# Last residual block: the second token half's products behind the first head's queries, and the first eight ids ahead of the other eight

**Profiler page.** How to read it: one execution, slowest core, us unless ns; L and a number is a source line. 1 busy time by engine, 2 the same in 40 slices (tenths; PEclk the granted TensorE clock), 3 DMA queues, 4 the chain that set the end, 5 groups by cost and what they waited for, 6 DMA issues and landing times.

```text
span 3301.0 us, 37648 instructions
## 1 busy us (share of the span) xinstructions
PE 2902.0 (88%) x14041; PEld 2377.5 (72%) x14041; DVE 2587.1 (78%) x3912; ACT 1715.0 (52%) x2799; POOL 638.6 (19%) x536
## 2 busy tenths in 40 slices
PE   8999999999999999999999999997655341269998
PEld 7998998888888888888888888872212241257776
DVE  7786767776456878787556676689998899999998
ACT  6554555664444555555444674222434588645444
POOL 1000000000000000000000000375545333346664
PEclk9999999999999999999999999999788555589999
DMA  7555555555555555556556557999999999989998
GB/s 240 161 148 158 163 164 167 179 168 200 191 178 186 184 191 191 184 192 200 192 190 229 161 173 247 323 415 417 408 422 408 418 427 417 420 323 398 398 391 321
DMA packets 424909, 870.12 MB, mean 264 GB/s; under 512 B 18615, under 2 KB 248920, under 8 KB 391192
## 3 DMA queue, kind: packets, MB, share of 16 engines
q1 hardware_dynamic: 347776, 454.20, 41.3%
q0 software_dynamic: 75936, 413.17, 30.9%
q10 hardware_dynamic: 1016, 0.35, 0.0%
HBM read 865.56 MB, written 2.10 MB: 263 GB/s over the span
## 4 chain that ended last, share of the span: by engine, by line
PE 73%; DVE 11%; DMA 8%; issue 4%; POOL 2%; ACT 2%; DVEq 0%; SPq 0%; ACTq 0%; POOLq 0%
PE W L1794 15%; PE W L1845 12%; PE W L1847 12%; PE W L1846 12%; PE W L1791 8%; PE W L2012 6%; DMA Ub<-in_peer_u,ids 4%; DVE Ub L3192 4%; DMA Vx<-in_peer_v,vid 3%; DVE X L3250 2%; PE T L2008 2%; PE M L1898 2%; PE M L1984 1%; POOL Ub L3349 1%; PE W L1749 1%
## 5 line engine op out<-in xcount | busy, mean ns | idle before, releaser
L2740 DVE TENSOR_TENSOR wl<-raw,wh 128x1024 fp32r<-128x1024 f32 (+1 forms) x720 | 850.5, 1186 | 556.6 <-ACT wh L2150 554.9
L2150 ACT ACTIVATE wh<-raw 128x1024 fp32r<-128x1024 f32 (+1 forms) x720 | 740.7, 1031 | 887.0 <-PE W L1847 573.1
L1794 PE MATMUL W<-u,wh 128*128 128x512 f32 x2176 | 674.9, 395 | 1.5 <-DVE u L2702 0.8
L3192 DVE CUSTOM_DVE_ANT_0 Ub<-Ub,W 128x2048 f32<-128x2048 f32 x226 | 511.9, 2284 | 27.0 <-DMA Ub<-in_peer_u,ids 19.6
L1791 PEld LDWEIGHTS W<-u,wl 128*128 128x128 f32 x2176 | 396.1, 188 | 87.6 <-issue 0.7
L1845 PE MATMUL W<-wh,u 128*128 128x512 f32 (+1 forms) x1152 | 436.1, 379 | 1.2 <-DVE u L3101 1.0
L1847 PE MATMUL W<-wh,u 128*128 128x512 f32 (+1 forms) x1152 | 427.9, 371 | 0.0
L1846 PE MATMUL W<-wl,u 128*128 128x512 f32 (+1 forms) x1152 | 427.4, 371 | 0.0
L1791 PE MATMUL W<-u,wl 128*128 128x256 f32 x2176 | 422.2, 280 | 0.3 <-DVE u L2702 0.3
L1984 PE MATMUL M<-Vx,diag 128*128 128x512 f32 x416 | 223.4, 689 | 138.7 <-DMA Vx<-in_peer_v,vid 103.9
L1794 PEld LDWEIGHTS W<-u,wh 128*128 128x128 f32 x2176 | 336.0, 189 | 7.2 <-DVE wl L2740 1.0
(11 more groups left out here) (404 smaller groups left out, 4593.4 us busy)
## 6 DMA issues: line engine op xcount, KB each, us to landing
raw<-in_w_in SPq DMA_DIRECT2D x128, 1024.0 KB, 5.2
raw<-in_w_up SPq DMA_DIRECT2D x88, 1024.0 KB, 4.9
Vr<-in_peer_v SPq DMA_DIRECT2D x128, 512.0 KB, 6.4
raw<-in_w_down SPq DMA_DIRECT2D x44, 1024.0 KB, 5.0
raw<-in_w_in SPq DMA_DIRECT2D x144, 256.0 KB, 3.4
raw<-in_w_out SPq DMA_DIRECT2D x32, 1024.0 KB, 5.0
raw<-in_w_proj_a SPq DMA_DIRECT2D x16, 1024.0 KB, 5.0
Wb<-in_peer_w_q SPq DMA_DIRECT2D x16, 1024.0 KB, 9.1
```

What stands on the lines that cost most here:

```text
L1794: return q.matmul(pr[h][:, :], H[:, k, col(h)], u[:, k0 + k, :, :].rearrange("p a t -> p (a t)"), start=first, stop=last)
L2150: q.activation(wh[:, s % NS, 0:b.half], r, ACT.Copy).then_inc(s_hi, 1)
L2740: q.tensor_tensor(wl[:, s % NS, 0:b.half], r, wh[:, s % NS, 0:b.half].bitcast(F32), SUB).then_inc(s_lo, 1)
L3192: q.tensor_tensor_reduce(U[:, :], U[:, :], inputs[:, :], 1.0, 0.0, MUL, ADD, dots[t][:, k:k + 1]).then_inc(s_dot, 1)
```

**Old kernel.**

| what | value |
|---|---|
| median of three runs | 3307.88 us |
| profiled execution's own time | 3303.16 us |
| span of the profile | 3301.0 us |
| TensorE busy | 2902.0 us, 88% |
| VectorE busy | 2587.1 us, 78% |
| ScalarE busy | 1715.0 us, 52% |
| GpSimd busy | 638.6 us, 19% |
| mean granted TensorE clock | 0.932 |
| DMA, mean | 264 GB/s |
| chain that ended last | PE 73%, DVE 11%, DMA 8%, issue 4% |

**Task.**

```python
def second_block(...):
    ...
    h = h + jnp.concatenate([a_out, b_out], axis=-1) @ w_out[l]
    h = h + peer(rms_norm(h, ffn_norm_g[l]), peer_w_q[l], peer_sub_keys[l], peer_u[l], peer_v[l])

def peer(x, w_q, sub_keys, expert_u, expert_v):
    q = (x @ w_q).reshape(B, S, PEER_HEADS, 2, PEER_HALF)          # 8 heads, 2 x 128
    s = jnp.einsum('bshpk,hpnk->bshpn', q, sub_keys)
    top_s, top_i = lax.top_k(s, PEER_TOPK)                         # 16 of 128 on each side
    cand_s = (top_s[..., 0, :, None] + top_s[..., 1, None, :]).reshape(...)   # 256 pairs
    cand_i = (top_i[..., 0, :, None] * PEER_KEYS + top_i[..., 1, None, :]).reshape(...)
    best_s, pos = lax.top_k(cand_s, PEER_TOPK)                     # 16 of the 256
    ids = jnp.take_along_axis(cand_i, pos, axis=-1)
    g = jax.nn.softmax(best_s, axis=-1)
    ...
        u = jnp.take(expert_u, it, axis=0)                         # 128 rows of 2048 per token
        act = jax.nn.gelu(jnp.einsum('td,tkd->tk', xt, u)) * gt
        v = jnp.take(expert_v, it, axis=0)
        return jnp.einsum('tk,tkd->td', act, v)
```

**Patch.** Of the last residual block the first four sub-blocks stay as they were. For the other four only the first token half is multiplied (`half` with t = 0), added and turned (`turn_half`), then come the first head's queries of that half, and only then the second half's products of the four sub-blocks (`last_half`), its addition and turning and its queries. A sub-block counts as taken once its second half is done. The statistics of X are taken per half. Of the first head's 16 ids the best eight are selected and sent to GpSimd first (`first_pairs`), the others after. The loads of `Wb` and the other waits of the gathers are as before. In the planner, the landing time of the first chunks of `Wb` is counted from the end of the first half's products.

```diff
         c = s // 2
         if c not in self.landed:
             i = c - self.split_subs // 2
-            end = self.taken[self.split_subs - 1]
+            end = self.stream_end
             if i < NW:
                 self.landed[c] = end + 3.0 * max(0, i - 7)
...
+    def stream_last(self):
+
+        n = self.next_block
+        b = self.blocks[n]
+        self.until(lambda: self.pair_free[n % 2])
+        for s in range(b.first, b.end):
+            self.convert_upto(s + 1 + LOOK)
+            self.pump()
+            turned = [("turned", b.src, kk // 2) for kk in range(self.subs[s][1], self.subs[s][1] + b.kc // 2)]
+            self.until(lambda: self.when(*turned))
+            t = max([self.lo[s] + 0.1] + [self.ready[x] for x in turned])
+            if s == b.first:
+                t = max(t, self.pair_free[n % 2])
+            for part in range(2):
+                if part:
+                    self.pump()
+                if s < b.end - NS:
+                    self.taken[s] = self.put("PE", 1.36, t, "sub", s, part)
+                else:
+                    self.stream_end = self.put("PE", 0.68, t, "half", s, part, 0)
+        self.pair_free[n % 2] = None
+        self.next_block += 1
+        self.until(lambda: self.when("x1"))
+        t = self.put("DVE", 1.4, self.stream_end, "out", n, 0)
+        self.start((0, n), self.turn_half(0, t))
+
+    def last_half(self):
+
+        n = self.next_block - 1
+        b = self.blocks[n]
+        for s in range(b.end - NS, b.end):
+            for part in range(2):
+                self.pump()
+                self.taken[s] = self.put("PE", 0.68, 0.0, "half", s, part, 1)
+        t = self.pair_free[n % 2] = self.put("DVE", 1.4, self.clock["PE"], "out", n, 1)
+        self.done(("out", "res", 2, 3), t)
+        self.start((0, n), self.turn_half(1, t))
+
+    def turn_half(self, t, ready):
+        bank = (self.M0, self.M1)[t]
+        x = yield "PE", lambda: None if self.ranks.get(("turn", 5), 0) < 6 else self.free(ready, bank)
+        self.in_order("turn half", t)
+        self.uH[t] = (bank.name, bank.take(2))
+        x = self.put("PE", 0.5, x, "turn_half", t)
+        bank.free = self.done(("turned half", t), self.put("DVE", 0.4, self.put("ACT", 0.4, x)))
+        if t:
+            for k in (6, 7):
+                self.done(("turned", "u5", k), bank.free)
...
-    def peer(self):
-        t = yield "DVE", lambda: self.when(("turned", "u5", 6), ("turned", "u5", 7))
-        t = self.done("peer", self.put("DVE", 1.8, t, "peer"))
+    def peer(self, half):
+        t = yield "DVE", lambda: self.when(("turned half", half))
+        self.in_order("peer", half)
+        t = self.done(("peer", half), self.put("DVE", 0.9, t, "peer", half))
         self.put("ACT", 0.4, t)
+        if half:
+            self.done("peer", t)
+            return
         for j in range(4):
             yield "DVE", lambda: t
             self.done(("xn", 0, j), self.put("DVE", 0.7, t, "xn", 0, j))
...
+                self.last_half()
                 self.until(lambda: self.free(0.0, self.T0, self.T1))
                 self.first = self.T0.take(1), self.T1.take(1)
             for k0 in range(0, 16, 2):
-                self.until(lambda: self.when(("turned", "u5", k0 // 2)))
+                turned = ("turned", "u5", k0 // 2) if k0 < 12 else ("turned half", t)
+                self.until(lambda: self.when(turned))
                 self.pump()
                 s = b.first + k0 // 4
-                ready = max(self.loaded(s), self.when(("turned", "u5", k0 // 2)), self.pair_free[n % 2] if t == 0 else 0.0)
+                ready = max(self.loaded(s), self.when(turned), self.pair_free[n % 2] if t == 0 else 0.0)
                 self.taken[s] = self.put("PE", 4 * 0.224, ready, "first", t, k0)
...
-        yield "ACT", lambda: None if self.when("peer") is None else x
+        yield "ACT", lambda: None if self.when(("peer", t)) is None else x
...
-        self.put("DVE", 2.4, r, "top_pairs", t, h)
+        if t == h == 0:
+            self.done("first ids", self.put("DVE", 2.7, r, "first_pairs"))
+        self.put("DVE", 2.4 if t or h else 1.3, r, "top_pairs", t, h)
         yield "DVE", lambda: self.clock["DVE"] if step(2) else None
-        self.done(("ids", t, h), self.put("DVE", 3.1, r, "top_ids", t, h))
...
         for n in range(128):
-            t = yield "DVE", lambda: None if self.when(("ids", 0, n // 16)) is None else self.u_free(n)
-            self.get_u(n, max(t, self.when(("ids", 0, n // 16))))
+            ids = "first ids" if n < 8 else ("ids", 0, n // 16)
+            t = yield "DVE", lambda: None if self.when(ids) is None else self.u_free(n)
+            self.get_u(n, max(t, self.when(ids)))
...
-        for n in range(4):
+        for n in range(3):
             self.stream(("res", 2, n))
             if n == 0:
                 self.add("peer_loads")
                 self.start((1, 0), self.turn_keys())
-        self.start((0, 1000), self.peer())
+        self.stream_last()
+        for half in range(2):
+            self.start((0, 1000 + half), self.peer(half))
...
+            def turn_half(t):
+                name, before = plan.uH[t]
+                added = plan.at["res", 2, 3]
+                e.wait_ge(s_bank[name], before)
+                e.wait_ge(s_pair[added % 2], plan.pair[added] + t + 1)
+                for i in range(4):
+                    m = q.transpose(banks[name][:, col(i)], turn_from[5][:, t, col(12 + i)], ident[:, :])
+                m.then_inc(s_uT, 1)
+
+            def operand_ready(b, kk, halves=(0, 1)):
+                if b.src == "u5" and kk >= 12:
+                    for t in halves:
+                        name, before = plan.uH[t]
+                        e.wait_ge(s_bank[name], before + 2)
...
-                    operand_ready(b, kk)
+                    operand_ready(b, kk, (t,))
...
+            def half(s, part, t):
+                b, k0, _, _ = subs[s]
+                o = pairs[blocks.index(b) % 2][t][:, 0:b.n]
+                H = wh[:, s % NS, 0:b.half].rearrange("p (k n) -> p k n", n=b.n)
+                L = wl[:, s % NS, 0:b.half].rearrange("p (k n) -> p k n", n=b.n)
+                e.wait_ge(s_lo, s + 1)
+                for k in range(part * b.kc // 4, (part + 1) * b.kc // 4):
+                    operand_ready(b, k0 + k)
+                    xh, xl = operands(b, k0 + k)
+                    q.matmul(o, xh[:, col(t)], H[:, k, :], start=False, stop=False)
+                    q.matmul(o, xh[:, col(t)], L[:, k, :], start=False, stop=False)
+                    i = q.matmul(o, xl[:, col(t)], H[:, k, :], start=False, stop=s == b.end - 1 and k == b.kc // 2 - 1)
+                if t and part:
+                    i.then_inc(s_taken, 1)
+                elif part and s == b.end - 1:
+                    i.then_inc(s_first, 1)
...
+            def turn_half(t):
+                name, before = plan.uH[t]
+                gain, g0 = turn_gain[5]
+                e.wait_ge(s_uT, turned_at(5, 10) + t + 1)
+                e.wait_ge(s_kept, 3)
+                for i in range(2):
+                    m = q.activation(u5[:, 12 + i, col(t)], banks[name][:, col(i)], ACT.Copy, scale=gain[:, g0 + 12 + i:g0 + 13 + i])
+                m.then_inc(s_bank[name], 1)
...
-            def peer():
-                root(10, ms)
-                root(11, ms)
+            def peer(t):
+                root(10 + t, ms)
...
-                    e.wait_ge(s_first, 1)
+                    e.wait_ge(s_first, 2)
...
-                e.wait_ge(s_rstd, 12)
+                e.wait_ge(s_rstd, 11 + t)
...
+            def turn_half(t):
+                name, before = plan.uH[t]
+                gain, g0 = turn_gain[5]
+                e.wait_ge(s_bank[name], before + 1)
+                e.wait_ge(s_kept, 3)
+                for i in range(2, 4):
+                    m = q.tensor_scalar(u5[:, 12 + i, col(t)], banks[name][:, col(i)], gain[:, g0 + 12 + i:g0 + 13 + i], None, MUL)
+                m.then_inc(s_bank[name], 1)
...
-                    e.wait_ge(s_taken, b.end)
-                    for i in range(2):
+                    if half == (0,):
+                        e.wait_ge(s_first, 1)
+                    else:
+                        e.wait_ge(s_taken, b.end)
+                    for i in half or range(2):
...
-                    for i in range(2 if m == 2 else 0):
+                    for i in (half or range(2)) if m == 2 else ():
                         e.wait_ge(s_pair[n % 2], plan.pair[n] + i + 1)
                         stats(i, j, X[:, i, CK[j]])
...
-            def peer():
-                for t in range(2):
-                    mean_square(t)
-                for t in range(2):
-                    inverse(10 + t)
+            def peer(t):
+                mean_square(t)
+                inverse(10 + t)
 
             def xn_part(p, j):
                 e.wait_ge(s_g2, 16)
-                e.wait_ge(s_rstd, 12)
```

(95 more changed lines are left out.)

**Estimate beforehand.** The prediction took the tail to be bound by DMA bytes, with gathers setting the pace; 4 us gained at the gathers against about 3 us given back made 3306.5 us, range 3299 to 3312.

**After the run.** Change in run time: +0.24%.

The changed kernel takes 3314.81 us (median of 14 runs, 3309.53 to 3320.08) against 3306.82 us for the kernel before (14 runs). The ratio is 1.0024, 95% interval 1.0017 to 1.0031: about 8 us slower, clear of the measurement's noise. The profiled execution has a span of 3309.6 us against 3301.0.

The account below looks back on a forecast made before the run.

Parts of the forecast that it names:

- TensorE's sum of work is unchanged, so that still ends near 2098.5: Head 0's second half on TensorE, which the first two gathers also wait for, was to end near 2098.5 as before.
- the first gather gain 4 us: First U gather on GpSimd: moves earlier by about 4 us, not 7, since it also waits for head 0's second half.
- now fall into VectorE's search: On VectorE, some 2 us of the second half's addition and statistics land in the search; ids near 2097 instead of 2102.9.
- The third gather, said not to move: The third U gather waits for head 1's products, which were said not to move.
- The late loads: Query weights wait 8 to 10 us longer; DMA loses some 7 us around 2082 to 2089, wins back idle share around 2100.
- some 3 us given back: Cost side of the sum: about 3 us given back, against 4 us gained at the gathers.
- The tail bound by bytes: In mid-tail the gathers set the pace, DMA engines at 1.01 and 416 GB/s; DMA time lost and won back nearly cancels.
- The prediction's strongest rival: Late weights take bandwidth from the first gathers, no idle time is recovered: 3313 us; slower by over 0.2% had chance 0.11.

**Why the prediction was wrong.**

**The main cause.** The forecast was 3306.5 us, about 1 us faster; the changed kernel took 3314.8 us against 3306.8, 8.0 us slower. The second half's sum was put behind VectorE's whole search for the first half's 16 ids, so TensorE had to wait for it in the second half's queries, and the first gathers, which need TensorE to be done there, went out 3 us later instead of earlier. With the sum moved right behind the first eight ids, the kernel went from 3313.7 to 3308.2 us: 5.5 us, with the work behind the first head in the order of the kernel before in both. Some 3 us more are the late weight loads: the kernel before with only those loads delayed took 3309.7 us against 3306.3, and the changed kernel freed of most of TensorE's wait, in the old order, kept 3.1 us over the kernel before. 5.5 and 3.4 us make 8.9, against 8.7 us for the changed kernel in the old order and 8.0 us for the change itself. These are differences of medians, each uncertain by some 2 to 3 us, and the 5.5 us hold in the old order only: in the planner's own order the same move won back 2.4 us (3314.8 to 3312.4).

**The step that failed: "TensorE's sum of work is unchanged, so that still ends near 2098.5".** The work was unchanged, the end was not. It came at 2105.10, 6.6 us late: 2.37 us of idle time until VectorE's addition, 1.11 us of turning with nothing beside it, 1.36 us more until the turned sum was copied, and the last 16 matmuls took 3.78 us where they would have taken 1.8 (56 of them took 6.25 us in the kernel before); part of this is a lower clock, told at the end. The prediction, which had the first gather gain 4 us from that end, had the piece in hand: it said that some 2 us of addition and statistics "now fall into VectorE's search", and charged them to the ids. It did not ask who waits for them. The addition was ready to start at 2091.1, when the products ended, and started at 2098.10, because the planned order had it behind the search. The Trainium skill, page "PSUM — Partial Sum Buffer", section "Engine vs sequencer instructions", says that VectorE's queue is strictly first in, first out; this trace agrees, with 7.0 us of search run while a ready addition stood behind it.

**The ids were not what the gathers waited for.** The prediction set the first eight near 2097; they came at 2094.4, better than that. It also saw that the first two gathers need TensorE as well. With TensorE at 2105.1 the early ids were worth nothing: the first gather went out at 2105.97, released by TensorE, against 2102.92 before. Even in the kernel with the sum moved early it left 0.87 us behind TensorE's last product, as here, with its ids out 6 us before. The third gather, said not to move, went from 2106.29 to 2113.07, since the second head's queries started as much later.

**The late loads were right in mechanism and nearly in size.** The prediction put the loss at some 7 us of DMA time around 2082 to 2089 and expected part of it back. The stretch 2080 to 2092 shows 124 instead of 386 GB/s, 3.1 MB, which is 7.5 us at 417 GB/s; 1.4 MB of it, 3.3 us, came back in 2092 to 2110, where the late chunks filled a stretch in which 303 GB/s had moved before. The net of 4.2 us is near the 3.4 us of the kernel that had only this. In the prediction's sum some 3 us given back stood against 4 us gained at the gathers. That gain was a loss.

**The tail bound by bytes held.** From 2200 to 2800 us the DMA engines move 417 GB/s in both kernels. The 2.64 MB that the changed kernel was behind at 2300 make 6.3 us, and its last U gather is 6.0 us late. TensorE's wait shows in bytes too: in 2110 to 2150 the kernel with the sum moved early moves 373 GB/s, the same kernel without the move 335, which is 1.5 MB or 3.6 us. The rest of the change's loss, 2.6 of the 8.6 us between the two profiled spans, arises behind the last U gather and was not traced.

**The prediction's strongest rival** was that the late weights take bandwidth from the first gathers and win nothing back. It named 3313 us, close to the measured time, but that is luck: the late weights did win back their 1.4 MB, and the larger part of the loss came from TensorE's wait. They did share the engines with the gathers. The Trainium skill, page "Trainium Kernel Development and Optimization", section "Key Constraints", says that DMAs from the SP and GpSimd queues run on the same 16 engines and interleave; the trace agrees, in that the first dot product started 7.8 us after its gather was issued, and 5.7 us before the change.

**The order behind.** That the planner ordered the later work anew was a rival that the prediction left out. With the old order behind, and all else as changed, the kernel took 3313.7 us, so the order alone is not what made the change slow. It did matter once TensorE's wait was gone: with the sum early and the new order it took 3312.4 us, with the sum early and the old order 3308.2 (6.1 and 3.1 us over the kernel before, timed beside each). In the new order TensorE waits 3.65 us for ScalarE near 2142, as it does in the changed kernel itself (3.69 us), and in the old order it does not; that this wait makes the difference was not tried by itself.

**What stays open.** What the early ids bring by themselves was not isolated: the kernel that put the second half's products back ahead of the first head's queries took 3313.9 us, but had a wait of 4.70 us of its own. The profiles of all the experiments' kernels but the one with late loads alone run some 2 us behind from the first 60 us on, ahead of the change; if all their runs do, the early sum in the new order won back 4 us instead of 2, and the rest of 3.1 us is about 1 us. The 5.5 us compare two kernels that both have it. Loading the weights on time while the second half's products run later was not tried: those loads go into places that the products still read.

**What to carry to other kernels.**

When work is moved behind other work, follow its result too: find the next reader of each piece that moves, and the place in each engine's fixed order where the step between them now stands. A sum of busy times on one engine stays the same and says nothing about its end if another engine's queue comes in between. And in a tail bound by bytes, a buffer given up later is paid for in bytes not moved: multiply the missing GB/s of the stretch by its length, subtract what later stretches win back, and compare with the shift of the last transfer.

**What the runs showed of the hardware.**

TensorE's clock fell to its lower level around waits of 2.37 and 1.36 us. In the changed kernel it was idle for 2.37 us, turned four tiles in 1.11 us and was idle for 1.36 us; the granted clock of 2100 to 2104 us (third number from the right) is 0.50, which is 1.2 of 2.4 GHz, and 16 matmuls took 3.78 us:

```profile
2100.00:2104.00 4.00, 2.68 (x12) 2.69 (x13) 1.16 (x5) 2.20 (x4) 0.00 (x0) 0.50 1.09 387
```

With the sum moved early only 0.88 us of idle time stood there; the granted clock stayed at 1.00 from 2096 to 2104, and the same 16 took 2.05 us. So about 1.7 us of the lost 6.6 us of TensorE is clock and not waiting, and some 0.5 us of the turning as well, which took 0.60 us there. The Trainium skill, page "TensorE: Matmul & The Clock Gate", section "What's actually happening", says that there are only these two levels; the stretch of four microseconds at 0.50 agrees, and 0.85 and 0.79 in the stretches beside it would be means of the two.

The length of a wait alone did not tell when the clock fell. In the changed kernel with the old order behind, the same two waits stood around a turning of 0.66 us, and the 16 matmuls took 3.18 us. Near 2142, behind 3.69 us of idle time, the changed kernel did eight score matmuls in 1.16 us; with the sum moved early, and the new order, they took 2.08 us behind 3.65 us.
